# Seven products for eight in one more stage of a three-block fp32 kernel, with two reorderings around it

**Trace summary.** The page is one execution under the profiler, slowest core; times in us unless marked ns, Lnnn a source line. Parts: engine busy times, 40 slices in busy tenths (PEclk is TensorE's granted clock), DMA queues, the critical chain, the costliest instruction groups (busy, mean ns, idle before and its releaser), DMA issues.

```text
span 2105.3 us, 32163 instructions
## 1 busy us (share of the span) xinstructions
PE 2081.6 (99%) x12026; PEld 1842.8 (88%) x12026; DVE 900.3 (43%) x2436; ACT 406.4 (19%) x983; POOL 486.0 (23%) x331
## 2 busy tenths in 40 slices
PE   8999999999999999999999999999999999999998
PEld 6658788888888899998888888899998888889998
DVE  4143443972353166811991444246721033314451
ACT  2231421122112122110121212122202114311000
POOL 0000010000000077860000000057871000007883
PEclk9999999999999999999999999999999999999999
DMA  5303444433433454444443333444544432345443
GB/s 202 123 21 120 140 140 147 139 120 128 151 120 123 158 173 168 158 163 140 146 140 120 122 138 125 146 170 163 173 166 140 140 120 100 118 142 180 164 167 130
DMA packets 42299, 297.22 MB, mean 141 GB/s; under 512 B 4801, under 2 KB 4929, under 8 KB 8513
## 3 DMA queue, kind: packets, MB, share of 16 engines
q1 hardware_dynamic: 42176, 295.55, 41.0%
HBM read 294.48 MB, written 1.05 MB: 140 GB/s over the span
## 4 chain that ended last, share of the span: by engine, by line
PE 56%; DVE 1%; ACT 1%; issue 0%; ACTq 0%; DVEq 0%
PE bank L672 56%; PE bank L671 0%; ACT arena L1154 0%; ACT sq L1157 0%; DVE bank L1522 0%; DVE arena L1850 0%; DVE arena L1843 0%; DVE arena L1928 0%; ACT L1150 0%; DVE tmp L1846 0%; ACT arena L1125 0%; ACT arena L1256 0%; DVE arena L2130 0%; DVE arena L1522 0%; DVE arena L1794 0%
## 5 line engine op out<-in xcount | busy, mean ns | idle before, releaser
L672 PE MATMUL bank<-xn,ring 128*128 128x256 f32 (+3 forms) x4256 | 840.4, 357 | 1.1 <-DMA ring<-wstream 1.1
L672 PEld LDWEIGHTS bank<-xn,ring 128*128 128x128 f32 (+1 forms) x4256 | 737.0, 190 | 96.0 <-issue 3.7
L672 PE MATMUL bank<-arena,ring 128*128 128x256 f32 (+3 forms) x3606 | 690.0, 348 | 12.6 <-DMA ring<-wstream 9.6
L672 PEld LDWEIGHTS bank<-arena,ring 128*128 128x128 f32 x3606 | 598.2, 191 | 90.1 <-DMA ring<-wstream 10.2
L1470 POOL TENSOR_TENSOR sq<-sq 128x256 f32<-128x256 f32 (+1 forms) x35 | 26.1, 745 | 1329.7 <-ACT sq L1157 1323.0
L1125 ACT ACTIVATE arena<-bank 128x256 f32 (+6 forms) x280 | 111.6, 401 | 747.7 <-PE bank L672 635.6
L672 PE MATMUL bank<-arena 128*128 128x128 f32 (+6 forms) x1664 | 238.1, 295 | 0.9 <-ACT arena L1125 0.9
L672 PEld LDWEIGHTS bank<-arena 128*128 128x128 f32 (+2 forms) x1664 | 202.1, 189 | 25.5 <-issue 15.9
L1522 DVE SCALAR_TENSOR_TENSOR arena<-arena,par (+2 forms) x536 | 214.5, 483 | 0.3
L672 PE MATMUL bank<-arena,h_res 128*128 128x128 f32 x1192 | 140.9, 275 | 1.1 <-DVE arena L1928 1.1
L672 PEld LDWEIGHTS bank<-arena,h_res 128*128 128x128 f32 x1192 | 136.9, 192 | 1.3 <-DVE arena L1928 1.3
(11 more groups left out here) (197 smaller groups left out, 1339.2 us busy)
## 6 DMA issues: line engine op xcount, KB each, us to landing
ring<-wstream SPq DMA_DIRECT2D x262, 1024.0 KB, 4.8
ring<-wstream SPq DMA_DIRECT2D x15, 768.0 KB, 4.2
cst<-consts SPq DMA_DIRECT2D x1, 2616.0 KB, 15.2
ring<-wstream SPq DMA_DIRECT2D x4, 512.0 KB, 3.6
h_res<-tokens SPq DMA_DIRECT2D x2, 544.0 KB, 5.2
out<-arena SPq DMA_DIRECT2D x1, 1024.0 KB, 4.1
ring<-wstream SPq DMA_DIRECT2D x2, 384.0 KB, 3.3
ring<-wstream SPq DMA_DIRECT2D x2, 288.0 KB, 2.8
```

The costliest lines, as they stand in the source:

```text
L672: return pe.matmul(o, lhs, rhs, start=start, stop=stop, skip_group_check=True)
```

**Starting point.**

| | us |
|---|---|
| median of 3 executions | 2109.51 (2105.71 to 2110.17) |
| profiled execution, own time | 2107.47 |
| span of its trace | 2105.3 |
| PE (TensorE) busy | 2081.6 (99%) |
| DVE (VectorE) busy | 900.3 (43%) |
| POOL (GpSimd) busy | 486.0 (23%) |
| ACT (ScalarE) busy | 406.4 (19%) |

**Computes.**

```python
h = rmsnorm(x, norm1_g)
proj = h @ w_in                     # slices: a value, a gate, q, k, v, index q/k, gates, ...
conf = value * sigmoid(gate)        # 1024 + 1024 columns of proj
conf = depthwise_conv(conf, taps=31)
conf = silu(layernorm(conf)) @ w_conf_out
...
x = x + mix @ w_o
x = x + ffn(rmsnorm(x, norm2_g))    # up: 2 x 2816 columns, down: 2816 rows
```

**Change tried.** Three parts. First, the stage `a` of both middle layers (three turns of a value block and a gate block, so six blocks a layer) is done by `fast_block` instead of raw blocks; its sums stand in `mg`, its mixed weights in `h_res` and `ya`. For this, k tiles are paired even with odd instead of low half with high half. Second, in the raw stage after a norm (`unscaled`) the first block does k tiles 0 to 5 of both output tiles, and then k tiles 6 and 7 of each, with `totals` after the first output tile is finished. Third, the spreading of the query and key norm and the sums for the layer norm (`row_spread`, `centre_sums`) come two blocks later in TensorE's queue: the gate stage `g1` is split into one turn ahead of them and two behind.

```diff
-        pl(n + "a", "w_in_2", l, 3, 2, 8, two(ao + 256, ao + 1280))
+        fast(n + "a", "w_in_2", l, 3, 2, lambda it, q: ao + 256 + 1024 * q + 256 * it)
...
-        pl(n + "g1", "w_in_2", l, 3, 2, 8, seq(go + 1536))
+        pl(n + "g1a", "w_in_2", l, 1, 2, 8, seq(go + 1536))
+        pl(n + "g1b", "w_in_2", l, 2, 2, 8, seq(go + 2048))
...
             def halves(stage, q, nk, widths, rhs, T, first=True, last=True, held=None, ready=None,
-                       token_major=False, between=None):
+                       token_major=False, between=None, late=0):
...
+                    multiply(t, off, range(nk - late))
                     off += width
-                    done = f"slot_done{slot}" if t == len(widths) - 1 else "main_done"
-                    ins.then_inc(*e.done(done, ("pe", (stage, q, t)) if last else None))
-                    if between and t == 0:
-                        between()
+                    if not late:
+                        finish(t)
+                for t, width in enumerate(widths if late else ()):
+                    multiply(t, sum(widths[:t]), range(nk - late, nk))
+                    finish(t)
...
                     halves(stage, q, 8, [P, P], lambda k: xg[:, k, 0:T], T,
                            ready=None if q else [(keys[-1], "xg", j) for j in range(ND)],
-                           between=None if q else totals)
+                           between=None if q else totals, late=2 if T == S and q == 0 else 0)
...
                 unscaled(L + "a0", ["N3", "L0.n1"] if l == 0 else [L + "n1"], xg_l, S)
-                blocks(L + "a", 8, x256, S, ready=normed(L + "n1"))
+                F = f"L{l}"
+                fast_stage(F, "a", 3, 2, of_tokens(xn), (F, "x"), normed(L + "n1"))
...
                 blocks(L + "g0", 8, x256, S)
+                blocks(L + "g1a", 8, x256, S)
                 row_spread(L + "qk", 5, 1)
                 centre_sums(L + "ln", 8, lambda j: ac[:, j, :], [(L + "ac",)])
-                blocks(L + "g1", 8, x256, S)
+                blocks(L + "g1b", 8, x256, S)
...
-                if block[1:] == ("up", 0, 0):
-                    pool.wait_ge(*e.at(((block[0], "up"), "sum", 2)))
+                if block[1:] in (("up", 0, 0), ("a", 0, 0)):
+                    pool.wait_ge(*e.at(((block[0], "up" if block[1] == "up" else "x"), "sum", 2)))
...
                 normed(L + "n1", xg_l)
+                for j in range(ND):
+                    dve.wait_ge(*e.at((L + "n1", "xn", j)))
+                F = f"L{l}"
+                token_sums((F, "x"), xn)
...
-                with e.turns(L + "a", 3) as i:
-                    for t in range(2):
-                        j = 2 * i + 2 + t
-                        dve.wait_ge(*e.at(("pe", (L + "a", 0, t))))
-                        b = e.bank_of((L + "a", 0, t))
-                        dve.wait_ge(*e.at((L + "ag", t)))
-                        stt(tile(cp, j)[:, CK - 1:S + CK - 1], tile(ac, j), 1.0, psum[b][:, 0:S],
-                                   ALU.add, ALU.mult).then_inc(*e.frees((L + "a", 0, t), (L + "cp", t)))
+                for it in range(3):
+                    unite((F, "a", it, 0), fo_p[0], 0, *([(F, "cp", it - 1)] if it else []))
+                    unite((F, "a", it, 1), fo_p[1], 0, *([(F, "ag", it - 1)] if it else []))
+                    dve.wait_ge(*e.at((F, "ag", it)))
+                    stt(cp[:, 2 * it + 2:2 * it + 4, CK - 1:S + CK - 1], ac[:, 2 * it + 2:2 * it + 4, :], 1.0, fo_p[0],
+                        ALU.add, ALU.mult).then_inc(*e.step((F, "cp", it)))
```

More of the change, by code:

```diff
@@ L54, in quarters, with evens @@
     return np.concatenate([tile(k + dk, c) for dk, c in parts for k in first], 1)
+def evens(w, col):
+    return quarters(w, col, range(0, w.shape[0] // P, 2), 1)
 def stream_plan():
@@ L69, in stream_plan, with fast @@
     two = lambda a, b: (lambda it, q: span((a, b)[q] + 256 * it))
+    def fast(stage, weight, layer, its, per, col):
+        add(stage, weight, layer, its=its, n=per, size=2048, part=lambda w, it, q: evens(w, col(it, q)))
     pl("A.lat0", "a_w_in", 0, 1, 1, 8, lambda it, q: span(0))
@@ L109, in stream_plan @@
         add(n + "up", "w_up_2", l, its=10, n=2, size=2048,
-            part=lambda w, it, q: quarters(w, FFN * q + 256 * it + 256, range(4), 4))
+            part=lambda w, it, q: evens(w, FFN * q + 256 * it + 256))
         add(n + "down", "w_down_2", l, its=4, n=3, size=None, part=down_quarters)
@@ L124, in stream_plan @@
     add("C.up", "w_ffn_gate_3+w_ffn_up_3", 0, its=10, n=2, size=2048,
-        part=lambda w, it, q: quarters(w[q], 256 * it + 256, range(4), 4))
+        part=lambda w, it, q: evens(w[q], 256 * it + 256))
     add("C.down", "w_ffn_down_3", 0, its=3, n=3, size=None, part=down_quarters)
@@ L143, in down_quarters @@
     return quarters(w, 256 * it, DOWN_PAIRS[q], 11)
-FAST = ("L0.up", "L0.down", "L1.up", "L1.down", "C.up", "C.down")
+FAST = [f"L{l}.{part}" for l in range(2) for part in ("a", "up", "down")] + ["C.up", "C.down"]
 def block_order(plan):
@@ L504, in write_program @@
         flat = lambda a: a.rearrange("p n t -> p (n t)")
-        mixed_l = [flat(h_res[:, :, :])[:, 0:SLOT], flat(mg)]
         sums_of = lambda a: a.rearrange("p (s k t) -> p s k t", s=4, t=P)
-        sum_up_l = sums_of(flat(scp)[:, 0:16 * P])
+        sum_up_l, sum_x_l = sums_of(flat(scp)[:, 0:16 * P]), sums_of(flat(mg))
+        mixed = {"h_res": flat(h_res[:, :, :])[:, 0:SLOT], "ya": flat(ya), "mg": flat(mg)}
         sum_down_l = sums_of(arena[:, 8 * (2 * S + CK - 1) + 24 * S:][:, 0:44 * P])
@@ L523, in write_program @@
         xg_c = retn
-        mixed_c = [mixed_l[0], flat(area(1, SLOT))]
+        mixed["c"] = flat(area(1, SLOT))
         sum_up_c = sums_of(flat(area(4, 4 * P)))
@@ L531, in write_program @@
         fo_p, both_p, inverse_p = (pairs(4), pairs(5)), pairs(4), psum[6][:, 0:S]
[L533 to L541, removed]
@@ L543, in pairs_of @@
-        def pairs_of(block):
-            return 4 if block[1] == "up" else len(DOWN_PAIRS[block[3]])
-        def mixed_of(block):
[L549 to L556, removed]
+        sums_at = {("C", "up"): sum_up_c}
@@ new lines, in write_program, with sums_at_k @@
+        for L in ("L0", "L1"):
+            sums_at.update({(L, "x"): sum_x_l, (L, "up"): sum_up_l})
+        for r, ks in enumerate(DOWN_PAIRS):
+            for L, where in (("L0", sum_down_l), ("L1", sum_down_l), ("C", sum_down_c)):
+                sums_at[L, "down", r] = where[:, :, ks[0]:ks[-1] + 1]
+        fast_blocks = [(*stage.split("."), it, q) for stage, _, _, kw in plan if stage in FAST
+                       for it in range(kw["its"]) for q in range(kw["n"])]
+        def sums_at_k(sums, which, k):
+            return sums_at[sums][:, which, k]
@@ new lines, in pairs_of, with slot_of, home_of @@
+        def pairs_of(block):
+            return len(DOWN_PAIRS[block[3]]) if block[1] == "down" else 4
+        def slot_of(block):
+            return order[f"{block[0]}.{block[1]}", block[2], block[3]][0]
+        def home_of(block):
+            first = slot_of((*block[:2], 0, 0))
+            if slot_of(block) == first:
+                return "h_res"
+            return "c" if block[0] == "C" else {"a": "ya", "up": "mg", "down": "mg"}[block[1]]
+        def mixed_of(block):
+            return mixed[home_of(block)][:, 0:4 * pairs_of(block) * P]
@@ L557, in before_in_slot, with before_in_home @@
+        def before_in_home(block):
+            same = [b for b in fast_blocks[:fast_blocks.index(block)] if home_of(b) == home_of(block)]
             return same[-1] if same else None
@@ L683, in halves, with multiply, finish @@
                 banks = held or []
+                seen, ended = set(), {}
+                def multiply(t, off, ks):
+                    for k in ks:
+                        if ready and k not in seen:
+                            turn = isinstance(ready[k][0], tuple)
+                            pe.wait_ge(*(e.at_turn(*ready[k]) if turn else e.at(ready[k])))
+                        seen.add(k)
+                        if token_major:
+                            ended[t] = mm(banks[t], slice(0, P), slice(0, total), rhs(k)[:, P * t:P * t + P], w[:, k, :],
+                                          start=k == 0, stop=k == nk - 1)
+                        else:
+                            ended[t] = mm(banks[t], slice(0, widths[t]), slice(0, T), w[:, k, off:off + widths[t]],
+                                          rhs(k), start=first and k == 0, stop=last and k == nk - 1)
+                def finish(t):
+                    done = f"slot_done{slot}" if t == len(widths) - 1 else "main_done"
+                    ended[t].then_inc(*e.done(done, ("pe", (stage, q, t)) if last else None))
+                    if between and t == 0:
+                        between()
                 for t, width in enumerate(widths):
@@ L687, in halves @@
                         pe.wait_ge(*e.emptied((stage, q, t)))
```

(139 more changed lines are left out.)

11 lines of the change are left out of this document (6 added, 5 removed).

**Effect.** The kernel needs nearly the same time, 0.42% more.

The changed kernel took 2115.84 us (median of 5, 2115.07 to 2117.91) against 2105.71 us (median of 5, 2105.58 to 2110.17) for the kernel before, run beside it: ratio 1.0042, 95% interval 1.0031 to 1.0053. It is slower, by about 9 us by this ratio (10 us between the medians), where a gain of 3 us was forecast. The profiled execution after has a span of 2114.0 us, 8.7 us more than before; PE is busy 2079.3 us, 2.3 us less than before; it stood still for 34.7 us of the span (2114.0 - 2079.3) where it was 23.7 before (2105.3 - 2081.6).

A forecast was written before the change was run, and what follows sets the result against it. TensorE, busy 99% of the span, was taken to bound the kernel everywhere the change acts. Terms of -7.7, -1.0 and +5.8 gave about -3 us, so 2106.5 us, with a range of 2101 to 2111 us.

The forecast's parts named there:

- a seven-product block takes 6.26 us: Stage `a`, both layers: a block takes 6.26 us instead of 6.9, twelve blocks at 0.64 us saving 7.7 us.
- 5.8 us of new wait in five places: Stage starts: 1.2 us of new TensorE wait at each of three `up` starts, 1.6 and 0.6 us at two of `a`.
- the start of `a` in the first layer: One of two `a` starts, where sums and mix are new; the two were given 1.6 and 0.6 us of wait.
- GpSimd's mixing keeps up: Stage `a`: GpSimd mixes a block's weights in 4.9 us, within the 6.26 us of a seven-product block.
- what the late k tiles save is little: Two boundaries behind an FFN: TensorE's waits for gained activations come to 1.1 us; the sum counts 1.0 us saved.
- What they cost: Late k tiles move the sum of squares, inverse, xn, sums and mix back 2.6 us, about 0.5 us of it absorbed.
- spreading the norm two blocks later costs nothing on TensorE: Norm spreading: TensorE has work there, so no cost; the convolution on VectorE gets room that the shorter stage takes.
- the late first mix carries over to the second and third block: Each `a` stage: late mixing carries on, 1.5 us more at five starts, about 2114 us; chance of slower overall 0.10.

**Why the prediction was wrong.**

The main cause of the outcome, shown: in the first layer's stage `a`, eight VectorE products that read two tensors from SBUF are held up by GpSimd's new mixing of weights beside them. The products took 12.49 us instead of 2.77, the join behind them (VectorE's putting together of the seven products) came late, and TensorE stood 7.47 us and then ran sixteen matmul records in 3.75 us instead of 1.95 at half the clock. With the products moved behind the stage the kernel took 2105.97 us instead of 2115.84; with them left in place and one operand put in PSUM, 2105.11 us. With them moved, the ratio to the kernel before is 0.9988 (0.9978 to 0.9998), where a gain near 0.15% had been forecast: this one missing term is most of the miss. That the rest comes so near the forecast is partly luck, as the dips of the clock (below) alone move a run by some 2 us.

Point by point:

- Forecast: a seven-product block takes 6.26 us for a raw block's 6.9, and twelve blocks give 7.7 us. Right. With the products moved and the late k tiles undone (the last two k tiles of the first raw block again done with the others), the first layer's stage and what follows it up to the row sums took 96.32 us instead of 100.24, which is six times 0.65, and the kernel 2099.44 us, ratio to before 0.9961 (0.9947 to 0.9976), some 8 us.
- Forecast: at a stage's start the seven-product form needs the normalised activations `xn`, then four sums, then GpSimd's first mix, 5.8 us of new wait in five places. Right in kind and size for that chain, 5.6 us in five places (0.97 us at an `up` start, 1.70 at the first layer's `a`). But this was the step that failed, by what it left out: the start of `a` in the first layer was costed as sums and mix alone, and VectorE's other work there was put at nothing. GpSimd's mixing keeps up, as forecast; VectorE beside it does not, and the join that frees the third block's bank stands behind that work in VectorE's queue. That is the 7.5 us, and near 2 us of lower clock after it.
- Forecast: what the late k tiles save is little, about 1 us, read from waits of 1.1 us. Little, but undersized: 0.9 us at each of the two boundaries behind an FFN, 1.8 us in all, of which the list of waits shows only 0.2 (1.1 before, 0.9 after). What they cost was mis-sized too: undoing them alone took the kernel from 2115.84 to 2109.45 us, since all 5.6 us of first-mix waits went with them, and 2.5 us of the join's wait. The forecast had put part of those 5.6 us down to the seven-product form itself.
- Forecast: spreading the norm two blocks later costs nothing on TensorE. Right by time, within some 2 us: alone on the kernel before it gave a ratio of 1.0000 (0.9991 to 1.0010). The dips of the clock there, 1.7 or 3.4 us each, came out longer in the profiled run of the changed kernel, but with the same move in place other runs show short ones as well.
- Named as the strongest way to a loss: the late first mix carries over to the second and third block, since GpSimd needs 4.9 us each, and the time is 2114 us. That this is near the measured 2115.84 us is luck: the blocks after the wait came every 6.25 us, and the wait was for VectorE.

That such products are held up could have been read in the trace before. There VectorE's sums of activations run once without GpSimd beside them, ahead of `up`, and later, for the down product, while it mixes. A timeline row of the first kind and the group of the second between 780 and 900 us (busy us, mean ns):

```profile
744.55 0.69 DVE L1928 TENSOR_TENSOR arena<-xn 128x512 f32<-128x512 f32 x1
```

```profile
L1928 DVE TENSOR_TENSOR arena<-arena 128x512 f32<-128x512 f32 x2 | 4.7, 2332 | 0.0
```

The same operation of the same size takes 0.69 us alone and 2.33 us beside the mixing, with no idle time shown: the time spent held up counts as busy. The joins, which read one input from PSUM, show nothing of the kind: the same operation of a join takes 0.42 us at 827.81, with GpSimd idle, and at 752.77, beside its mixing. The Trainium skill, SBUF — State Buffer, "Who interferes with whom", has this as a rule: a VectorE instruction with two SBUF inputs contends with a GpSimd instruction that reads SBUF, because its second input comes through a read interface that the two share, and one with at most one SBUF input, outside the two-port performance modes, does not. The trace agrees: the eight products took 12.49 us with both operands in SBUF and 2.74 us with one in PSUM, at the same place.

**What to carry to other kernels.**

Before GpSimd is given work in a stage, list what VectorE does there and how many of its inputs lie in SBUF. Operations with two of them are not to be costed at their old length: here eight products took the time of about eight mixing instructions. If anything that TensorE needs stands behind them, move them away or give them an operand in PSUM; both were tried here, and either took 10 to 11 us off. When a chain is put on the start of a stage, look for a reordering in the same change that starts the chain later; here the late k tiles did that to the mix, and the two costs met in the same place. And read a busy bar against the same operation elsewhere in the trace, since being held up looks like work.

**What was not expected of the hardware.**

- VectorE's eight products with two SBUF inputs took 1.63 us each on average beside GpSimd instructions of 1.3 to 2.6 us, and 0.42 us each in the kernel before, where GpSimd is idle; GpSimd lost little in return, one block's mixing taking 5.35 us from start to start (316.14 to 321.49) against 5.10 where the products were moved away (316.98 to 322.08).
- A stand of 7.47 us of TensorE was followed by a stretch at 1.2 GHz that cost about 2 us more, so this wait was dearer than its length.
- The dip of the clock around the norm spreading costs 1.7 or 3.4 us in one place or the other from kernel to kernel, with the same work in it. What sets it was not tried.
